# A feed-forward's output projection as seven half products in place of full ones, in the last sub-layer of a transformer backbone

**Trace summary.** The page is one execution under the profiler, slowest core; times in us unless marked ns, Lnnn a source line. Parts: engine busy times, 40 slices in busy tenths (PEclk is TensorE's granted clock), DMA queues, the critical chain, the costliest instruction groups (busy, mean ns, idle before and its releaser), DMA issues.

```text
span 2396.6 us, 35104 instructions
## 1 busy us (share of the span) xinstructions
PE 2305.4 (96%) x13789; PEld 1951.2 (81%) x13789; DVE 1354.7 (57%) x2169; ACT 574.9 (24%) x1475; POOL 185.5 (8%) x252
## 2 busy tenths in 40 slices
PE   6999999999999999899999999999999999979998
PEld 3788889964546888788888999888899968568997
DVE  4377748564544777346776585677646521545531
ACT  3111111222223454431111113211111211542210
POOL 1100000001111333000000000000000000000000
PEclk7999999999999999999999999999999999999999
DMA  8555548532220000123555584355456523023562
GB/s 289 200 160 175 177 116 234 133 95 81 61 66 22 1 1 1 36 71 110 179 167 164 147 216 142 97 174 176 143 134 156 158 71 106 18 71 124 175 180 66
DMA packets 311468, 293.11 MB, mean 122 GB/s; under 512 B 6713, under 2 KB 292019, under 8 KB 311219
## 3 DMA queue, kind: packets, MB, share of 16 engines
q1 hardware_dynamic: 290611, 215.90, 30.4%
q0 software_dynamic: 20736, 75.51, 10.2%
HBM read 290.34 MB, written 1.05 MB: 122 GB/s over the span
## 4 chain that ended last, share of the span: by engine, by line
PE 89%; DVE 5%; ACT 3%; issue 2%; DMA 1%; SPq 0%; POOL 0%; DVEq 0%; POOLq 0%; ACTq 0%
PE bank L810 38%; PE bank L932 17%; PE bank L664 13%; PE bank L1010 3%; PE bank L774 2%; PE bank L1308 2%; PE bank L1130 2%; PE bank L1141 1%; PE bank L1069 1%; DMA mring<-in_w_mod 1%; PE bank L642 1%; DVE room L2369 1%; PE bank L1100 1%; PE bank L700 1%; PE bank L1151 1%
## 5 line engine op out<-in xcount | busy, mean ns | idle before, releaser
L810 PE MATMUL bank<-hs,ring 128*128 128x256 f32 (+1 forms) x2112 | 446.8, 356 | 7.5 <-ACT hs L1480 5.4
L810 PEld LDWEIGHTS bank<-hs,ring 128*128 128x128 f32 x2112 | 366.0, 192 | 56.6 <-issue 13.2
L932 PE MATMUL bank<-big,ring 128*128 128x128 f32 x2904 | 330.2, 275 | 0.0
L932 PEld LDWEIGHTS bank<-big,ring 128*128 128x128 f32 x2904 | 327.4, 192 | 0.2
L810 PE MATMUL bank<-room,big 128*128 128x256 f32 (+1 forms) x1408 | 296.7, 353 | 0.3
L810 PEld LDWEIGHTS bank<-room,big 128*128 128x128 f32 x1408 | 242.1, 191 | 27.8 <-DVE room L2051 1.1
L1921 DVE SCALAR_TENSOR_TENSOR mring<-mring,cond 128x1024 f32<-128x1024 f32 x196 | 240.2, 1278 | 8.6 <-DMA mring<-in_w_mod 8.6
L664 PE MATMUL bank<-hs,ring 128*128 128x512 f32 (+2 forms) x592 | 233.4, 548 | 0.0
L664 PEld LDWEIGHTS bank<-hs,ring 128*128 128x128 f32 (+1 forms) x592 | 109.8, 188 | 105.8 <-issue 102.2
L544 POOL DMA_DIRECT2D mring<-in_w_mod x144 | 76.2, 530 | 1079.0 <-DVE mring L1915 492.1
L810 PE MATMUL bank<-room,ring 128*128 128x256 f32 (+1 forms) x704 | 150.0, 356 | 2.5 <-ACT room L1516 1.8
(11 more groups left out here) (318 smaller groups left out, 3176.0 us busy)
## 6 DMA issues: line engine op xcount, KB each, us to landing
ring<-in_ffn_w_in SPq DMA_DIRECT2D x88, 1024.0 KB, 5.9
ring<-in_ffn_w_out SPq DMA_DIRECT2D x56, 1408.0 KB, 7.2
mring<-in_w_mod POOLq DMA_DIRECT2D x144, 512.0 KB, 4.0
ring<-in_gdn_w_in SPq DMA_DIRECT2D x16, 1024.0 KB, 5.7
ring<-in_diff_w_in SPq DMA_DIRECT2D x12, 1024.0 KB, 5.1
ring<-in_gdn_w_out SPq DMA_DIRECT2D x4, 1024.0 KB, 5.0
ring<-in_diff_w_out SPq DMA_DIRECT2D x4, 1024.0 KB, 4.9
cst<-in_consts SPq DMA_DIRECT2D x1, 1344.0 KB, 10.2
```

Source lines behind the costliest of these rows:

```text
L810: last = mm(bank[:, (g0 + b) % 4, 0:width], w[:, k, jj * P:(jj + 1) * P], rhs[:, k, 0:width], start=start and k == 0, stop=(k == KC // 2 - ...
L932: last = mm(bank[:, (go + b) % 4, 0:P], w[:, k, :], rhs[:, k, :], start=start and k == 0, stop=(k == FH - 1), skip_group_check=True)
```

**Old kernel.**

- time, median of 3 runs: 2397.53 us (2396.16 to 2398.89)
- the profiled execution's own time: 2398.3 us
- its span in the profile: 2396.6 us
- mean granted TensorE clock: 0.984
- TensorE matmul busy: 2305.4 us (96%)
- VectorE busy: 1354.7 us (57%)
- ScalarE busy: 574.9 us (24%)
- chain that ended last, by engine: PE 89%, DVE 5%, ACT 3%
- HBM read: 290.34 MB, 122 GB/s over the span

**Reference program.**

```python
def rmsnorm(x, gain):
    xf = x.astype(F32)
    y = xf * lax.rsqrt(jnp.mean(xf * xf, axis=-1, keepdims=True) + NORM_EPS)
    return (y * gain.astype(F32)).astype(x.dtype)

def swiglu(h, w_in, w_out):
    g, u = jnp.split(h @ w_in, 2, axis=-1)
    return (jax.nn.silu(g) * u) @ w_out

def ffn_sublayer(x, mod_j, g_pre, g_post, w_in, w_out):
    h = pre(x, mod_j, g_pre)
    return x + MACARON_W * mod_j[2] * rmsnorm(swiglu(h, w_in, w_out), g_post)
```

**Change tried.** The last feed-forward's output now takes the seven-product form too. Its two column halves are the latents 0 to 127 and 128 to 255, so one pass of four rounds makes all eight blocks of features. Each round has seven products of 11 matmuls on 128 columns. VectorE makes four sums of activations once and four sums of weights in each round, and three additions of partial results. The rows of the residual and of the output are turned between the sixth and the fifth product of each round, over four PSUM banks in place of two. They are put together in the ring that the modulation's weights used, since the sums of the activations take their former place. The weights of the second feature block of a pair are loaded ahead of the first. The diff, cut to its core:

```diff
@@ -68,6 +68,18 @@
 
 LATE_STEPS = {1: ((0,), (1, 2)), 2: ((3,), (4, 5)), 4: ((6,), (7,))}
 SIDES = 2 * KC // 2
+XY_ORDER = [("x", 0), ("x", 1)] + [item for p in (1, 2, 3) for item in
+                                   (("x", 2 * p), ("x", 2 * p + 1), ("y", 2 * p - 2), ("y", 2 * p - 1))] + [("y", 6), ("y", 7)]
+
+
+def out_sides(n):
+
+    return SIDES if n in FAST else KC // 2
+
+
+def out_side(n, p):
+
+    return 1 - p // (KC // 2) if n in FAST else 0
 SHARED = 6
 
...
@@ -393,8 +405,7 @@
 
         rows_in = flat_big[:, 0:len(ROWS) * P].rearrange("p (a b) -> p a b", a=len(ROWS))
         x_in = flat_big[:, 1024:1024 + NC * D].rearrange("p (t d) -> p t d", t=NC)
-        x_rows = flat_big[:, FC * TOK:FC * TOK + 2 * D].rearrange("p (t d) -> p t d", t=2)
-        y_rows = flat_big[:, FC * TOK + 2 * D:FC * TOK + 4 * D].rearrange("p (t d) -> p t d", t=2)
+        x_rows, y_rows = mring[:, 0:2, :], mring[:, 2:4, :]
         names = list(ROWS)
         b_mod_col = [prm[:, names.index(f"b_mod{l}"), :] for l in range(DEPTH)]
...
@@ -502,14 +513,9 @@
                     for r in range(2):
                         load(w_in, u + last + r, u + last + r, KC, 256, (FC - 2) * P + r * DFF)
                     uo = u + FC
-                    if n in FAST:
-                        for p in range(SIDES):
-                            for half in range(2):
-                                load(w_out, uo + 2 * p + half, out_slot(uo, p, half)[0], FC, P, (2 * (p % (KC // 2)) + 1 - half) * P)
-                    else:
-                        with sp.Fori(0, KC // 4) as it:
-                            for r in range(4):
-                                load(w_out, uo + it * 4 + r, uo + r, FC, P, it * 512 + r * P)
+                    for p in range(out_sides(n)):
+                        for half in range(2):
+                            load(w_out, uo + 2 * p + half, out_slot(uo, p, half)[0], FC, P, (2 * (p % (KC // 2)) + 1 - half) * P)
                 else:
                     w_in, w_out = (gdn_w_in[0], gdn_w_out[0]) if kind == "gdn" else (diff_w_in[0], diff_w_out[0])
                     parts = [0, D, 2 * D, 3 * D] if kind == "gdn" else [D, 0, 2 * D]
...
@@ -933,7 +939,7 @@
                                       stop=(k == FH - 1), skip_group_check=True)
                             if k == 0 and frees:
                                 last.then_inc(S["unit_started"], 1)
-                            if k == 1 and p == SIDES - 1 and done == "out4_done":
+                            if n in FAST and k == 1 and p == SIDES - 1 and done == "out4_done":
                                 last.then_inc(S["acc_done"], 2 * KC)
                         last.then_inc(S[done], 1)
 
...
@@ -988,29 +994,6 @@
                         pe.wait_ge(S["o2_copied"], done + 1)
                         pe.wait_ge(S["o_weights_made"], done * 4 + 4)
                         out_product(p, p % 2, t12, side_s[at][0], False, "out5_done")
-
-                if n == 5:
-                    uo, go = u0 + FC, g0
-
...
                     ones_sum(pre_event(5, 0), range(4))
                 else:
 
-                    def turn_row(src, at, k):
-
+                    def turn_row(which, k):
+
+                        src, at = (xs, 4 + k % 2 * 2) if which == "x" else (hs, 5 + k % 2 * 2)
+                        if k > 1:
+                            pe.wait_ge(S["xy_copied"], XY_ORDER.index((which, k - 2)) + 1)
+                        if which == "y":
+                            pe.wait_ge(S["acc_freed"], go + k + 5)
                         for t in range(2):
                             last = turn(bank[:, at, t * P:(t + 1) * P],
                                         src[:, k, CTX + t * P:CTX + (t + 1) * P], ident)
                         last.then_inc(S["xy_turned"], 1)
 
+                    def rows_between(p):
+
+                        turn_row("x", 2 * p)
+                        turn_row("x", 2 * p + 1)
+                        if p:
+                            turn_row("y", 2 * p - 2)
+                            turn_row("y", 2 * p - 1)
+
                     pe.wait_ge(S["x_updated"], KC + 4 * 9)
-                    for q in range(KC):
-                        out_group(0, q, 0, slice(0, LAT))
-                        if q:
-                            pe.wait_ge(S["xy_copied"], 2 * q - 1)
-                        turn_row(xs, 4, q)
-                        if q:
-                            pe.wait_ge(S["acc_freed"], go + q + 4)
-                            turn_row(hs, 5, q - 1)
+                    for p in range(KC // 2 + 1):
+                        if p < KC // 2:
+                            out_first(p)
+                        if p:
+                            out_last_two(p - 1)
+                        if p < KC // 2:
+                            out_rest(p, lambda: rows_between(p))
+                    turn_row("y", KC - 2)
                     post_sum(post_event(n, 0))
-                    pe.wait_ge(S["acc_freed"], go + KC + 4)
-                    pe.wait_ge(S["xy_copied"], 2 * KC - 1)
-                    turn_row(hs, 5, KC - 1)
+                    turn_row("y", KC - 1)
 
 
...
 
                 nc.scalar.preload_act_table(ACT.Sqrt)
                 act.wait_ge(S["scales_ready"], 2 * n + 2)
-                if n in FAST:
-                    e, ahead, made_o = post_event(n, 1), pre_event(n + 1, 1), FAST.index(n) * SIDES
+                if n in SPLIT:
+                    made_o = SPLIT.index(n) * SIDES
...
-                        v = 1 - p // (KC // 2)
+                        v = out_side(n, p)
                         ev = post_event(n, v)
                         if q > 2:
                             act.wait_ge(S["ssq_added"], ev * (KC - 1) + q - 2)
                         fn(sq[:, q % 2, side[v]] if q else ssq[:, side[v]], hs[:, q, side[v]], ACT.Square
                            ).then_inc(S["out_squared"], 1)
                         last = fn(hs[:, q, side[v]], hs[:, q, side[v]], ACT.Copy, scale=post_scale[:, n, v, q:q + 1])
-                        if p == SIDES - 2 and q % 2 == 0:
+                        if n not in FAST:
+                            last.then_inc(S["acc_freed"], 1)
+                        elif p == SIDES - 2 and q % 2 == 0:
                             last.then_inc(S["acc_freed"], 13)
-                        if p == SIDES - 1:
+                        elif p == SIDES - 1:
                             last.then_inc(S["acc_freed"], 2 if q % 2 else 1)
 
-                    for p in range(SIDES + 1):
+                    sides = out_sides(n)
+                    for p in range(sides + 1):
                         done = made_o + p
-                        if p < SIDES:
...
-                    if n not in FAST:
-                        add_c22(FC - 1, 1)
-                        product_1(FC - 1, 1)
-                        add_c21(FC - 1, 1)
-                        product_2(FC - 1, 1)
...
@@ -2204,7 +2197,8 @@
                         for t in which:
                             if t:
                                 dve.wait_ge(S["o_sums_made"], made + t)
-                            elif at:
+                            elif at or n not in FAST:
+                                dve.wait_ge(S["act1_done"], before + FC)
                                 dve.wait_ge(S["act2_done"], before + FC)
                             else:
                                 dve.wait_ge(S["act1_done"], before + FC)
...
@@ -2241,14 +2235,21 @@
                                          ).then_inc(S["y11_added"], 1)
 
                     scales_post(n)
-                    scales_pre(n + 1)
+                    if n in FAST:
+                        scales_pre(n + 1)
                     out_weight_3(0)
                     add_c22(FC - 1, 1)
                     product_1(FC - 1, 1)
-                    out_sums(0, (0, 1))
+                    if n in FAST:
+                        out_sums(0, (0, 1))
                     add_c21(FC - 1, 1)
-                    out_weight_2(0)
+                    if n in FAST:
+                        out_weight_2(0)
                     product_2(FC - 1, 1)
+                    if n not in FAST:
+                        out_sums(0, (0,))
+                        out_weight_2(0)
+                        out_sums(0, (1,))
                     out_sums(0, (2,))
                     out_weight_4(0)
                     out_weight_1(0)
...
@@ -2623,20 +2623,37 @@
                         add_square(q, 0)
                 else:
 
-                    def copy_row(dst, at, k, done):
-                        dve.wait_ge(S["xy_turned"], done)
+                    def copy_row(which, k):
+
+                        dst, at = (x_rows, 4 + k % 2 * 2) if which == "x" else (y_rows, 5 + k % 2 * 2)
+                        dve.wait_ge(S["xy_turned"], XY_ORDER.index((which, k)) + 1)
                         v_.tensor_copy(dst[:, :, k * P:(k + 1) * P],
```

(68 more changed lines are left out.)

**Predicted.** The prediction took TensorE to bound the last sub-layer. Its terms, -7.2 + 1.2 + 0.45 + 0.35, sum to -5.2 us and gave a forecast of 2392.4 us, within 2389.8 to 2395.4.

**After the run.** The kernel needs nearly the same time, 0.21% less.

The changed kernel takes 2391.99 us (median of 10 runs, 2389.67 to 2396.06) and the kernel before, on the same chips, 2398.16 us (10 runs, 2394.73 to 2400.09). The ratio is 0.9979 with a 95% interval of 0.9971 to 0.9986, which is 3.4 to 7.0 us less. The interval is clear of 1, but it has 0.9980 in it: that the change is faster is shown, that it is faster by more than 0.2% is not. The forecast was 2392.4 us, within 2389.8 to 2395.4.

A forecast was written before the change was run, and what follows sets the result against it.

The forecast's parts named there:

- The first term given back: First round: third product waits on VectorE for first sum, weight sum and second sum, 1.62 us each; TensorE gap 1.2 us.
- The second: Last round: no first product covers ScalarE's copy after the fifth; about 0.4 us, entered in the sum as 0.45.
- The third: Behind the last product: a VectorE addition of 0.29 us now stands ahead of the square; 0.35 us.
- The fourth: Output stage's transposes: the forecast said they stay the same in number and gave them no term in its sum.
- The rival: Third weight sum, ahead of last gate additions, awaits weights: TensorE held 4 us, again in third round; about 2400 us; slower 0.05.

**Why the prediction held, and where its terms were off.**

**The main cause.** The change gains because it streams fewer columns in a stage in which TensorE is all that counts: in the kernel before, TensorE is busy for all 78.99 us from the first output matmul to the last product's end, at a granted clock of 1.00. Eight full output groups of 22 matmuls on 256 latents took 9.50 us each, 76.0 us. Twenty-eight products of 11 matmuls on 128 latents are 616 records (two for each float32 matmul) of 0.1117 us, 68.8 us: 7.2 us less. From the first output matmul to the span's end, 87.3 us became 82.3 us.

**The price of a half-width product.** The forecast took 0.2233 us for a matmul on 128 columns from the same form in another sub-layer, and not half of the 0.432 us that 256 columns cost. With nothing changed but the groups computed in two halves of 128 latents, the kernel's output stage grew by 2.60 us (the whole kernel's ratio is 1.0016, 1.0007 to 1.0026). One product of eight is worth 9.8 us at this width; a quarter of that goes to the narrower form.

**What was given back.** The forecast had three terms, and a sentence that the transposes stay the same in number. Against the two profiles and the runs:

| term | forecast | measured | from |
|---|---|---|---|
| products | -7.2 us | -7.2 us | 76.0 against 616 records of 0.1117 us |
| start of the first round | +1.2 us | +1.21 us | with one weight sum left out: 9.83 us in place of 11.04 us |
| copy ahead of the last two products | +0.45 us | +0.61 us | with the transposes there: 4.93 us in place of 0.35 + 5.19 us |
| tail behind the last product | +0.35 us | +0.11 us | 8.32 us before, 8.43 us after |
| transposes ahead of the last product's end | 0 | +0.19 us | 13 rows of features before, 14 after |
| sum | -5.2 us | -5.1 us | the profiles: -5.0 us |

The first term given back was right in mechanism and size: behind the last gate product VectorE makes two activation sums and a weight sum of 1.62 us each, and the product that needs the second activation sum waits. With the weight sum left out the wait was gone. The Trainium skill (VectorE: DVE Perf Modes, the section on the TRN2 errata) has (N + 151) / 0.96 ns for such a float32 addition of two tensors; for 1408 elements that makes an estimate of 1624 ns. By that, the trace agrees: 1612 to 1626 ns.

The second, the copy on ScalarE with its hand-over that the last round can't cover, was too small. Its mechanism was right, for with transposes put in its place the wait was gone. But the forecast priced it by the copy of 0.29 us and its hand-over as the chain of waits lists them, 0.35 us in this place, and rounded that up to 0.45; a stop costs TensorE about 0.25 us beyond what is listed. In a running stream a record starts 0.16 us before the one ahead of it ends, and this overlap is lost at a stop; the rest, 0.07 us in the first gap and 0.10 us in the last, are records that took longer. From their own first start the 44 records behind the two gaps took 5.15 and 5.19 us; where nothing stopped them, 44 records took 4.91 and 4.93 us, counted from the end of the record ahead. The first term did not miss this, since it was worked out from one start to the next.

The third was too large, and this step of the forecast was incomplete. It had the addition on VectorE that now stands ahead of the last square: it is there, and the sum of squares starts 1.39 us behind the last product in place of 0.98. What it left out is what stands between the sum of squares and the last row's transposes. Before, these began 0.71 us behind the sum of squares (2389.97 against 2389.26). They waited for the copy of the row of the output ahead of theirs, and that was the second of two that VectorE still had to make:
```profile
2389.08 0.75 DVE L2628 COPY big<-bank 128x256 f32<-128x256 f32 x2
...
2389.97 0.41 PE L1412 MATMUL bank<-cst,hs 128*128 128x128 f32 x2
```
After, only one copy is left there, since the last row of the residual is turned and copied earlier, and the transposes begin 0.44 us behind the sum of squares (2384.20 against 2383.76), as soon as TensorE is free:
```profile
2383.58 0.42 DVE L2630 COPY mring<-bank 128x256 f32<-128x256 f32 x1
...
2384.20 0.42 PE L1400 MATMUL bank<-cst,hs 128*128 128x128 f32 x2
```
The four banks in place of two, by which the last row no longer waits for this copy, need not be the reason: the copy ended at 2384.00, 0.2 us before the transposes began, and before the change they followed it by 0.14 us. This is read from the two timelines and was not run by itself.

The fourth was passed over: one more row, the last of the residual, is turned before the last product ends, some 0.2 us of transposes that before stood beside ScalarE's work in the tail.

That the sum came out 0.2 us from what the profiles show is in part luck: the copy's missing 0.16 us and the unseen row's 0.19 us are largely made up for by the 0.24 us that the tail had too much. So is the time, 0.4 us from the measured median: the forecast started from 2397.53 us, which was 0.6 us too low, and the measured gain was 1.0 us larger than forecast.

**The rival.** The way to a slower kernel was late weights, for a weight sum that now stands ahead of the last gate additions and again in the third round. It did not come about: that sum began at 2304.16, right behind the operation before it, and the next addition, at 2306.59, began 0.31 us behind the start of the copy that it waits for, as in the kernel before. From the second round to the fifth product of the last one TensorE had no gap.

**From -5.0 us to the medians' -6.2 us.** The interval of the ratio, -3.4 to -7.0 us, holds both. The first output matmul of the two profiles begins at 2309.29 before and 2308.50 after, and in the profiles of the four further kernels at 2309.04, 2309.64, 2309.79 and 2310.84, though the work up to there is all but the same. The kernel in which the transposes fill the gaps has the latest of all and one of the shortest output stages. So the start of this stage scatters by 2.3 us between the profiles. The last 1.2 us, between 5.0 and 6.2, lie within that scatter and stay open.

The new place of the rows, the ring of the modulation's weights in place of the big buffer, does nothing: alone, it left the stretch at 87.36 us, from 87.31.

**What to carry to other kernels.**

Price a product by a row that has its width; halving the columns did not halve the time here (0.432 against 0.223 us), and that took a quarter of what the saved product brought. Where TensorE runs without a gap, look for the steps that stand between two stages: the sums behind the last input of the first round and the copy with no product to hide it in the last gave back 1.8 of 7.2 us, and half of that (0.94 us of the stretch) was won again by moving TensorE's own transposes into the waits. Price such a wait from the start that is due to the start that comes, since the idle time that a profile lists leaves out the overlap of one record with the next. When an edit is worth less than the scatter of the runs, compare the stretch in which it acts between profiles, from the same first instruction to the end.

**What the runs showed of the hardware.**

With the granted clock at 1.00, a float32 matmul record took 0.2159 us on 256 columns and 0.1117 us on 128 (both in full products, the weights loaded anew for each). Doubling the 128-column record gives 7.5 ns more than the 256-column one, so a straight line through the two has a fixed part of 7.5 ns a record. This is no more than the kernel with its groups in halves said in another way: its 352 further records made the stretch 2.60 us longer, 7.4 ns each. What the fixed part is made of, no run here shows. The Trainium skill (TensorE: Matmul & The Clock Gate, Back-to-back issue gap) states a fixed part of about 2.5 ns for an isolated warm matmul, and adds that at a small width it under-counts a stream that loads weights for each. By 2.5 ns alone 352 records would make 0.9 us, an estimate; the measurement decides, and it goes the way that the page warns of.

A stop of TensorE cost about 0.25 us beyond the idle time that the profile lists, in both gaps, and this went where the gap went. Two thirds of it are the overlap of records: the 44 records ahead of the first gap span 5.08 us from their own first start to their last end, and take 4.91 us when the count begins at the end of the record ahead. The rest, 0.07 and 0.10 us, is a longer first record behind the stop (348 and 377 ns, where the records of the running stream last 275 ns). Where a gap was only made smaller, by four transposes ahead of it, the loss stayed: the 198 records behind it took 22.40 us, where at 0.1117 us they make 22.12.
